# Mixture-of-experts loop: expert rows stored by a scatter to their token's place, and the down product issued behind the next expert's gate and up product

**Trace summary.** One profiled execution on the slowest core, in us unless ns is written; L12 is line 12 of the kernel. 1 busy time (PEld: TensorE's weight loads), 2 busy tenths in 40 slices (PEclk: granted clock), 3 DMA queues, 4 the chain that ended last, 5 costly groups with the idle time before them and its releaser, 6 DMA issues.

```text
span 1153.0 us, 14360 instructions
## 1 busy us (share of the span) xinstructions
PE 1089.9 (95%) x5790; PEld 579.4 (50%) x5790; DVE 270.6 (23%) x730; ACT 233.1 (20%) x488; POOL 85.3 (7%) x128
## 2 busy tenths in 40 slices
PE   6999999999988899999979999999999998899895
PEld 3467877555655567774633333333333333344243
DVE  1122011466333324121241111111111110122314
ACT  2011001276211234000211111111111111111145
POOL 0020030000222200000000000000000000001000
PEclk9999999899999999999769999999999999999898
DMA  9961247220544457553329999999999999999901
GB/s 330 265 226 12 73 95 162 73 74 1 156 147 147 163 201 171 203 219 146 146 73 385 410 414 414 415 415 412 414 415 415 415 412 414 415 415 418 295 1 46
DMA packets 77423, 288.95 MB, mean 251 GB/s; under 512 B 21683, under 2 KB 26012, under 8 KB 56828
## 3 DMA queue, kind: packets, MB, share of 16 engines
q1 hardware_dynamic: 55068, 256.67, 58.2%
q0 software_dynamic: 21920, 31.15, 9.7%
q10 hardware_dynamic: 384, 0.41, 0.1%
HBM read 276.55 MB, written 15.62 MB: 253 GB/s over the span
## 4 chain that ended last, share of the span: by engine, by line
PE 46%; DMA 14%; DVE 1%; issue 1%; ACT 1%; SPq 0%; POOL 0%; ACTq 0%; DVEq 0%
PE ps L1046 14%; DMA ring<-in_w_exp_up_dram 14%; PE ps L541 8%; PE ps L1062 6%; PE ps L597 5%; PE ps L1023 5%; PE ps L1053 2%; PE ps L1031 1%; PE ps L562 1%; PE ps L970 1%; PE ps L578 1%; PE ps L604 1%; PE ps L532 1%; PE ps L826 0%; PE ps L1012 0%
## 5 line engine op out<-in xcount | busy, mean ns | idle before, releaser
L1046 PE MATMUL ps<-ring,reg_xh 128*64 128x512 f32 x512 | 148.1, 593 | 5.4 <-DMA ring<-in_w_exp_up_dram 3.1
L1046 PE MATMUL ps<-late,reg_xh 128*64 128x512 f32 x336 | 147.9, 593 | 5.2 <-DMA reg_k<-in_w_exp_up_dram 4.1
L1884 DVE TENSOR_TENSOR reg_xh<-reg_xh,ps 64x512 f32<-64x512 f32 x32 | 22.1, 692 | 347.3 <-ACT reg_xh L1364 347.3
L1046 PEld LDWEIGHTS ps<-ring,reg_xh 128*64 128x64 f32 x512 | 48.8, 137 | 100.6 <-issue 98.5
L1023 PE MATMUL ps<-reg_xh 128*64 128x512 f32 x384 | 90.1, 603 | 1.7 <-DVE reg_xh L1823 1.7
L1046 PE MATMUL ps<-reg_k,reg_xh 128*64 128x512 f32 x176 | 77.6, 594 | 0.0
L1364 ACT ACTIVATE reg_xh<-ps 64x512 f32<-64x512 f32 x32 | 34.0, 1063 | 212.8 <-PE ps L1046 212.8
L812 PE MATMUL ps<-reg_xh,ring 128*128 128x320 f32 x256 | 73.5, 436 | 0.0
L1046 PEld LDWEIGHTS ps<-late,reg_xh 128*64 128x64 f32 x336 | 45.3, 137 | 54.1 <-issue 54.1
L2061 POOL DMA_DIRECT2D y_rows<-reg_xh x29 | 23.2, 801 | 575.1 <-ACT reg_xh L1374 532.6
L706 PE MATMUL ps<-reg_xh,ring 128*128 128x285 f32 (+1 forms) x256 | 61.7, 405 | 2.3 <-ACT reg_xh L1216 2.3
(11 more groups left out here) (371 smaller groups left out, 1313.6 us busy)
## 6 DMA issues: line engine op xcount, KB each, us to landing
ring<-in_w_exp_gate_dram SPq DMA_DIRECT2D x21, 2048.0 KB, 25.3
ring<-in_w_in_dram SPq DMA_DIRECT2D x13, 2048.0 KB, 10.7
late<-in_w_exp_gate_dram SPq DMA_DIRECT2D x11, 2048.0 KB, 24.5
reg_k<-in_w_exp_up_dram SPq DMA_DIRECT2D x11, 2048.0 KB, 29.1
ring<-in_w_exp_down_dram SPq DMA_DIRECT2D x11, 2048.0 KB, 26.8
ring<-in_w_exp_up_dram SPq DMA_DIRECT2D x11, 2048.0 KB, 31.2
reg_o<-in_w_exp_down_dram SPq DMA_DIRECT2D x11, 2048.0 KB, 29.1
late<-in_w_exp_up_dram SPq DMA_DIRECT2D x10, 2048.0 KB, 30.2
```

What stands on the lines that cost most here:

```text
L1046: last = pe.matmul(out[64 * part:64 * part + 64, :], xb[:, k, :], ws_[part][:, k, :], start=(k == 0), stop=(k == KT - 1))
L1884: dve.tensor_tensor(sg.rearrange("p (m q) -> p m q", m=4), sg.rearrange("p (m q) -> p m q", m=4), ps[64:128, 2 + par, :].rearrange("p (q m ...
```

**Timings so far.**

- median of three runs: 1155.7 us (the lower two 1153.84 and 1155.7)
- profiled execution: 1154.9 us, span 1153.0 us
- TensorE matmul busy: 1089.9 us (95%)
- weight loads on PE: 579.4 us (50%)
- VectorE / ScalarE / GpSimd busy: 270.6 / 233.1 / 85.3 us
- DMA: 288.95 MB, mean 251 GB/s
- HBM read / written: 276.55 / 15.62 MB

**Reference program.**

```python
def moe_ffn(h, w_rg, b_rg, w_re, b_re, w_gate, w_up, w_down):
    ...
    def expert_block(args):
        tok, e, w = args
        xb = h_pad[tok]
        y = (jax.nn.silu(xb @ w_gate[e]) * (xb @ w_up[e])) @ w_down[e]
        return y * w[:, None]
    ...
    out = jnp.zeros((n + 1, d), h.dtype).at[slot_tok].add(y.reshape(cap, d))
    return out[:n]

# in layer_forward
    x = x + moe_ffn(h2, w_rg, b_rg, w_re, b_re, w_gate, w_up, w_down).reshape(b, s, D_MODEL)
    gate = jax.nn.sigmoid(rms_norm(x, norm_ple) @ w_ple_gate)
    x = x + gate * (pemb @ w_ple_proj)
```

**Patch.**

- Storing: the result of an expert goes to DRAM by an indirect scatter, one 2 KB half row per partition, each to the place of its token; slots without a token have an index past the bound and are not written. A table `slot_row` holds the index of each slot: it is preset to 8192, written out, filled by six indirect writes of one number per token, and read back before the first store. The area of token rows is filled with zeros in advance (2.6 MB). The six indirect gathers become six plain reads.
- Order: the down product of expert e-1 is issued behind gate and up of expert e and the gather for e+1, in two halves around the turn of the next rows. The hidden rows are turned by `transpose` in place of a product with the identity. VectorE and ScalarE do their steps in the order that fits. SyncE's queue loads gate and up of e+1 ahead of down of e.
- TensorE reads the largest expert count ahead of the loop, not behind it.

```diff
             def load_next(e, p):
                 sp.wait_ge(up_done, e - 2)
                 load_weights(e, 0, EXPERT_SLOTS[p][0])
                 load_weights(e, 1, EXPERT_SLOTS[p][1])
+            def load_down(e, p):
                 sp.wait_ge(down_done, e - 2)
                 load_weights(e, 2, EXPERT_SLOTS[p][2])
+            load_next(3, 0)
             with sp.Fori(1, 10) as i:
                 for p in range(3):
-                    load_next(i * 3 + p, p)
-            load_next(30, 0)
+                    load_next(i * 3 + p + 1, (p + 1) % 3)
+                    load_down(i * 3 + p, p)
             load_next(31, 1)
+            load_down(30, 0)
+            load_down(31, 1)
...
+            def turn_once(out):
+                for m in range(4):
+                    last = pe.transpose(out[:, SLOTS * m:SLOTS * m + SLOTS], sg[:, 128 * m:128 * m + 128], ident[64:128, 64:128])
+                return last
+            def down(w_down, hb, out, rows=(0, 1, 2, 3), sg_count=None):
                 w = w_down.rearrange("p (k n) -> p k n", k=4)
-                for m in range(4):
+                for m in rows:
                     for c in range(2):
+                        if (m, c) == (3, 1) and sg_count is not None:
+                            pe.wait_ge(sg_ready, sg_count)
                         last = pe.matmul(out[64 * c:64 * c + 64, :], hb[:, m, :], w[:, m, 512 * c:512 * c + 512],
                                          start=(m == 0), stop=(m == 3))
                 return last
...
-            def expert(i, p, keep=None, last_one=False):
+            def expert(i, p, keep=None):
                 e, par, turn_no = i * 6 + p, p % 2, i * 2 + p // 3 + 1
-                w_gate, w_up, w_down = EXPERT_SLOTS[p % 3]
+                w_gate, w_up = EXPERT_SLOTS[p % 3][0:2]
+                first, last_one = keep == -1, keep == 3
                 if keep is not None and keep >= 2:
                     pe.wait_ge(selT_ready, keep - 1)
                 pe.wait_ge(xe_ready, e + 1)
                 gate_up(slots[w_gate], slots[w_up], xe[par], ps[:, 2 + par, :]).then_inc(up_done, 1)
                 if not last_one:
                     gather(sel[1 - par], ps[:, 1 - par, :], sel_ready, e + 2, gathered)
+                if not first:
+                    before_down(i, p)
+                    w_down = EXPERT_SLOTS[(p - 1) % 3][2]
+                    down(slots[w_down], he[1 - par], ps[:, 5 - par, :], (0, 1))
+                if not last_one:
+                    turn_rows(xg_ready, e + 2, xg_turned)
+                if first:
+                    pe.wait_ge(sg_ready, 1)
                 else:
-                    pe.wait_ge(selT_ready, 3)
-                    pe.wait_ge(ye_ready, NE + 1)
-                    combine(0, ye[1]).then_inc(combined, 1)
-                    combine(1, ye[0]).then_inc(combined, 1)
-                pe.wait_ge(sg_ready, e + 1)
-                turn(ps[:, 6, :]).then_inc(turned, 1)
-                if not last_one:
-                    turn_rows(xg_ready, e + 2, xg_turned)
-                if keep is not None and keep < 3:
+                    down(slots[w_down], he[1 - par], ps[:, 5 - par, :], (2, 3), e + 1).then_inc(down_done, 1)
+                turn_once(ps[:, 6, :]).then_inc(turned, 1)
+                if keep in (0, 1, 2):
                     turn_sel(keep, 2 + par)
+            def before_down(i, p):
+                e, turn_no = i * 6 + p - 1, i * 2 + (p - 1) // 3 + 1
                 pe.wait_ge(he_ready, e + 1)
                 pe.wait_ge(ye_ready, e + 1)
-                pe.wait_ge(chunk_in[w_down], (turn_no + uses[w_down]) * 16)
-                down(slots[w_down], he[par], ps[:, 4 + par, :]).then_inc(down_done, 1)
-            with pe.Fori(0, 4) as i:
+                slot = EXPERT_SLOTS[(p - 1) % 3][2]
+                pe.wait_ge(chunk_in[slot], (turn_no + uses[slot]) * 16)
+            pe.wait_ge(ranked, 1)
+            most = pe.value_load(route[:, :].bitcast(I32)[0:1, 1019:1020], min_val=0, max_val=N)
+            for p in range(6):
+                expert(0, p, -1 if p == 0 else None)
+            with pe.Fori(1, 4) as i:
                 for p in range(6):
                     expert(i, p)
             for e in range(24, NE):
-                expert(e // 6, e % 6, e - STORED + 1 if e >= STORED - 1 else None, e == NE - 1)
-            pe.wait_ge(ranked, 1)
-            most = pe.value_load(route[:, :].bitcast(I32)[0:1, 1019:1020], min_val=0, max_val=N)
+                expert(e // 6, e % 6, e - STORED + 1 if e >= STORED - 1 else None)
+            pe.wait_ge(selT_ready, 3)
+            combine(0, ye[1]).then_inc(combined, 1)
+            before_down(NE // 6, NE % 6)
+            down(slots[EXPERT_SLOTS[(NE - 1) % 3][2]], he[1], ps[:, 5, :]).then_inc(down_done, 1)
+            pe.wait_ge(ye_ready, NE + 1)
+            combine(1, ye[0]).then_inc(combined, 1)
...
-            def expert(i, par, first=False, last_one=False):
+            def activated(i, par, last_one=False):
                 e = i * 2 + par
                 act.wait_ge(up_done, e + 1)
                     act.wait_ge(gathered, e + 2)
                     act.activation(xg, ps[:, 1 - par, :], ACT.Copy).then_inc(xg_ready, 1)
-                act.wait_ge(down_done, e + 1)
-                if last_one:
-                    act.wait_ge(combined, 1)
-                elif not first:
+            def result(i, par, first=False):
+                act.wait_ge(down_done, i * 2 + par + 1)
+                if not first:
                     act.wait_ge(ye_out[par], i * 16)
                 act.activation(ye[par], ps[:, 4 + par, :], ACT.Copy).then_inc(ye_ready, 1)
             act.sem_inc(ye_ready, 2)
             act.wait_ge(gathered, 1)
             act.activation(xg, ps[:, 0, :], ACT.Copy).then_inc(xg_ready, 1)
-            expert(0, 0, True)
-            expert(0, 1, True)
-            with act.Fori(1, NE // 2 - 1) as i:
-                expert(i, 0)
-                expert(i, 1)
-            expert(NE // 2 - 1, 0)
-            expert(NE // 2 - 1, 1, last_one=True)
+            activated(0, 0)
+            activated(0, 1)
+            result(0, 0, True)
+            activated(1, 0)
+            result(0, 1, True)
+            activated(1, 1)
+            result(1, 0)
+            with act.Fori(2, NE // 2 - 1) as i:
+                activated(i, 0)
+                result(i - 1, 1)
+                activated(i, 1)
+                result(i, 0)
+            activated(NE // 2 - 1, 0)
+            result(NE // 2 - 2, 1)
+            activated(NE // 2 - 1, 1, True)
+            result(NE // 2 - 1, 0)
+            act.wait_ge(down_done, NE)
+            act.wait_ge(combined, 1)
+            act.activation(ye[1], ps[:, 5, :], ACT.Copy).then_inc(ye_ready, 1)
             act.wait_ge(ranked, 1)
...
+            filled(dve, ("os", NB - 1))
+            dve.memset(reg_pc[:, 768:1024], 0.0).then_inc(blank, 1)
+            dve.memset(slot_row[:, :], NOWHERE).then_inc(blank, 1)
...
-                link(dve.tensor_scalar(i1, rk, float(SLOTS - 1), None, ALU.min))
-                link(dve.scalar_tensor_tensor(out=dest[:, 3 * k:3 * k + 3], in0=e_, scalar=float(SLOTS), in1=i1, op0=ALU.mult, op1=ALU.add))
+                link(dve.scalar_tensor_tensor(out=place[:, 3 * k:3 * k + 3], in0=rk, scalar=float(NE), in1=e_, op0=ALU.mult, op1=ALU.add))
+                if k == 1:
+                    dve.tensor_copy(placei, place).then_inc(ranked, 1)
...
+            def slot_rows():
+                dve.wait_ge(row_in, 32)
+                dve.tensor_scalar(slot_row[:, :].bitcast(U32), slot_row[:, :], cst[:, K_HALF:K_HALF + 1], None, ALU.add).then_inc(ranked, 1)
...
-            def expert_steps(i, par, last_one=False, keep=None):
+            def expert_steps(i, par, last_one=False, keep=None, first=False):
                 e = i * 2 + par
-                if not last_one:
-                    dve.wait_ge(gathered, e + 1)
-                    select(e + 1, sel[1 - par], 0).then_inc(sel_ready, 1)
-                dve.wait_ge(xg_turned, e + 1)
-                times_gain(xe[par]).then_inc(xe_ready, 1)
                 if keep is not None:
                     weigh_slots(keep)
+                if not last_one and keep != 2:
+                    dve.wait_ge(gathered, e + 1)
+                    select(e + 2, sel[par], 0).then_inc(sel_ready, 1)
                 dve.wait_ge(silu_done, e + 1)
                 dve.wait_ge(up_done, e + 1)
                 dve.tensor_tensor(sg.rearrange("p (m q) -> p m q", m=4), sg.rearrange("p (m q) -> p m q", m=4),
                                   ps[64:128, 2 + par, :].rearrange("p (q m) -> p m q", m=4), ALU.mult).then_inc(sg_ready, 1)
+                if not last_one:
+                    dve.wait_ge(xg_turned, e + 2)
+                    times_gain(xe[1 - par]).then_inc(xe_ready, 1)
                 dve.wait_ge(turned, e + 1)
```

(116 more changed lines are left out.)

9 lines of the change are left out of this document (4 added, 5 removed).

**Effect.** Faster: a run takes 1.4% less time than it did.

The changed kernel takes 1137.59 us (median of four runs, 1137.21 to 1140.43) against 1155.43 us: ratio 0.9855, 95% interval 0.9833 to 0.9878, so 1.45% faster. One of the four runs before took 1900.71 us; it counts in the medians given here and ahead, the other three have 1155.16 us, and the ratio leaves it out. The forecast was 1140 us.

The account below looks back on a forecast made before the run. DMA traffic and its order were taken to bound the expert loop's end. Stores 12.5 us and load order 5 us, less 4 to 5 us idle, plus 3.5 us behind the loop: 15 to 16 us off, 1140 us, between 1130 and 1149.

Parts of the forecast that it names:

- the 12 us forecast: Expert loop: the last gate and up product starts about 12 us earlier, from store traffic and load order less idle DMA.
- That the DMA sets the pace at the end of the loop, so that TensorE's savings do not show: Expert loop: TensorE's 14.7 us an expert holds until the three-expert lead is used up, then the DMA's 15.8 us.
- TensorE's 0.5 us an expert: Inside the expert loop: TensorE saves some 0.5 us an expert, which only deepens the wait for the up weights.
- Cheaper stores, 5.2 MB fewer, 12.5 us: Stores in the loop: over 29 experts about 2.4 MB written instead of 7.6, 12.5 us at 414 GB/s.
- New load order: 5 us gained at the end, 4 to 5 us of idle DMA at the start: Weight loads: last gate and up go ahead of one more down matrix, 5 us earlier; 4 to 5 us DMA idle at loop start.
- Behind the last gate and up product, 3.5 us off: Stretch to the last combine, 21.8 us: combine(1) behind the last down product and the early count read save about 3.5 us.

**Why the prediction was right, and which of its steps missed.**

The forecast was 1140 us (1130 to 1149), and 1137.6 us was measured. The total held because two errors of opposite sign met: the loop gave 23.5 us, about twice the 12 us forecast, and the stretch behind it, said to give 3.5 us, cost 6.8 us. That they nearly cancelled was luck; that the stores' DMA time is what counts was not.

**Main cause.** Before the change the loop ended at the pace of the DMA, and each full store of an expert's 64 rows took 0.90 us of the 16 DMA engines' time; the scatter of the used half rows takes 0.27 us. With the storing part alone (table, zeros, scatters, plain reads) the kernel was 12.1 us faster (1142.8 us against 1155.0). It would have been faster still, but there TensorE's pace of 14.7 us an expert sets the limit. Putting the full stores back into it, with the zeros moved to an area of their own, took the whole gain away (1151.3 us against 1152.1 of the kernel before beside it, ratio 0.9997, DMA rate back at 414 GB/s). The order part alone (down product put off, transpose, new load order, count read early) gave 4.1 us by the medians (1150.9 us against 1155.0). Together they gave 17.8: 14.15 us an expert on TensorE makes room for what the DMA has gained. The loop of the profiled executions shows it: 12.1 us shorter with the storing alone, 1.2 us with the order alone (in an execution 3.5 us above its kernel's median), 23.5 us with both.

**That the DMA sets the pace at the end of the loop, so that TensorE's savings do not show: right before the change, wrong once the stores are cheap.** With the order alone the last gate and up products still waited for weights. But the forecast called TensorE's 0.5 us an expert mere deepening of the wait. With the stores relieved it is needed: without the order part the loop stops at 455.9 us instead of 444.6, with no wait for a transfer ahead of its last gate and up product.

**Cheaper stores, 5.2 MB fewer, 12.5 us: mechanism right, size too small.** The sum took every byte at the mean rate of 414 GB/s. In the queues' own lines the old store costs 3.45 us per MB, the weights 2.41. Per store 0.63 us are saved (0.90 less 0.27), 18.3 us for the 29 stores, which all lie ahead of the last gate and up product. By the rate of the full engines (15.8 us an expert before, 15.1 after) it is 0.75 us an expert, 21.8 us. With the load order's 5 us, less 1.7 us more of idle time at the start, these make 21.6 to 25.1 us; the loop gave 23.5. When the changed kernel scattered all slots, unused ones too, to the old number of bytes, a store took 0.64 us: 0.26 us of the saving is the form of the store (mean packet 508 bytes before, 3.3 KB in that scatter), which the forecast put at nothing, and 0.37 us the unused rows. That kernel took 1145.5 us, 7.9 us more than the changed one. The Trainium skill, page "DMA: Bandwidth & Descriptors", section "Why small descriptors are slow (HBM only)", names a fixed overhead of about 3 cycles a packet beside 32-byte beats; this trace agrees in direction, but its 43% more per MB is larger than an estimate from that figure (19 cycles for the 16 of 512 bytes, 19%). The two stores also differ in being direct or indirect, so how much the packets' size alone makes is not shown.

**New load order: 5 us gained at the end, 4 to 5 us of idle DMA at the start: the second was mis-sized.** Over the 34 us from the loop's first load the DMA is idle for 2.4 us after and 0.7 us before (shares 0.93 and 0.98), because TensorE, without a down product between the first two experts, frees the gate and up buffers at 617.1 us instead of 620.3. With the old load order put back into the changed kernel it took 1145.5 us, 7.9 us more by the medians. In its profiled execution, 5.6 us above the median, the loop was 12.4 us longer, 6.4 us of it more idle DMA at the start and 5.3 us the one down matrix that again came ahead of the last gate and up product. There the down load waited until 625 us for its buffer, which the down product put off had not yet freed, and the next gate and up loads, whose buffers had been free since 618, were issued behind it. So the idle time that the forecast booked as a cost of the new load order is mostly one that this order avoids, given the new order of the products. The page "DMA: Bandwidth & Descriptors" of the Trainium skill, section "Anatomy of one DMA — SWDGE (gpsimd) path", says of transfers on GpSimd's path that a wait for a semaphore is held on the issuing sequencer before dispatch; this trace shows the same on SyncE's queue, where the gate and up loads stood behind the waiting down load.

**Behind the last gate and up product, 3.5 us off: wrong.** The forecast expected the idle time of 3.65 us ahead of the third combine to go, because the second combine would lie behind the last down product and the count would be read early. Instead it takes 24.3 us to the third combine, where it took 21.8. First, the order that puts the down product of expert e-1 behind gate and up of e also puts expert 30's down product (3.6 us) behind the last gate and up; the forecast left it out. Second, the second combine did not fill the idle time: after it 2.4 us of the 3.65 remained, and 3.9 us with the order part alone, which also reads the count early. So the read is not the main cause of this time; what is stays open. Third, the last gate and up product itself took 8.78 us instead of 7.09: the granted clock was 0.57 in its first 2.5 us, so part of it ran at the lower of the two levels, after a wait of 2.0 us for the weights. With all slots scattered the wait was 1.7 us and the product took 8.78 us; with the old load order the wait was 1.8 us and the product took 7.09 us at the full clock. So the length of the wait alone does not decide it; what does stays open.

**The end: not foreseen.** From the last output transfer to the end it takes 8.8 us instead of 4.2, in every kernel with the expert scatters and in none without. With the old stores written out one by one it took 4.2 us, and with the table, its six small scatters, the zeros and the plain reads, but full stores, 4.2 us too; so none of these is the cause. Why 29 scatters lengthen the end of the program is not shown. It costs 4.6 us of the gain.

The sum of the profiled executions closes: -23.5 in the loop, +2.5 to the third combine, -0.3 to the gated product, +4.6 at the end, -0.3 ahead of the loop, -17.0 us.

**What to carry to other kernels.**

Where the DMA is full, cost each stream by its queue's share of the engines' time over its own bytes, not by bytes over the mean rate: a minor stream can cost much more per byte (43% here). When two limits lie within a few per cent, reckon the second one at once: relief of the first is worth only the distance to the second, and a change that gives little alone (4.1 us here) can be what makes the other pay (5.7 us more). When a loop is software-pipelined, count the product that moves out behind its last turn, and put the load queue in the order of the new consumption, since an in-order queue starves behind one late wait.

**What the runs showed of the hardware.**

- 0.26 MB from SBUF to HBM took 0.90 us of 16 DMA engines as a store with packets of 508 bytes on average, and 0.64 us as a scatter with packets of 3.3 KB.
- Slots whose index lies past the bound cost little: a scatter of 128 half rows, of which 0.10 MB on average moved, took 0.27 us of the engines, of which the 0.10 MB make 0.24 us at the 2.45 us per MB of the scatter of all rows.
- A scatter landed 7.3 us after its issue (median), and 7.1 us after it when all rows moved; the full store landed 21.2 us after. So here the time to landing went with the form of the store, not with the number of rows.
- A program with 29 expert scatters ended 8.8 us after its last output transfer, programs without them 4.2 us.
